# Expert products of an MoE stage as fp32 matmuls on four 32-column strips, with the weights unsplit

## The diff under test

The weights are no longer split: the expert products are plain fp32 matmuls on weights as they were loaded. The 128 columns of the array are used as four strips of 32. Strips 0 to 2 hold the 80 rows (32, 32 and 16) against three quarters of the output columns, strip 3 holds the same rows one group at a time against the last quarter, so that four matmuls stand side by side. Gate and up are one product of 2048 columns (an entry of 1 MiB is one 128-row block of both), down one of 1024 (an entry is two blocks). Rows and hidden values are transposed in 32 x 32 blocks by VectorE. The three banks of gate and up alternate with three others, and down of an expert runs behind gate and up of the next one. The ring has 14 entries, six in the old slots and eight where the split weights were; 12 of them are loaded without waiting for the stored rows.

```diff
-            def product(E, m, out, ah, al):
-                low_done(pe, E, m)
-                wh, wl = w_h[m % NB], w_l[m % NB]
...
-                for k in range(4):
-                    c = c0 + k
-                    pe.matmul(out[0:SLOTS, :], ah[:, c, :], wh[:, k, :], start=(first and k == 0), stop=False)
-                    pe.matmul(out[0:SLOTS, :], ah[:, c, :], wl[:, k, :], start=False, stop=False)
-                    ins = pe.matmul(out[0:SLOTS, :], al[:, c, :], wh[:, k, :], start=False, stop=(last and k == 3))
+QUADS = ((0, 32), (32, 32), (64, CAP_S + CAP_P - 64))
+            def gate_up(E):
+                b0 = gu_banks(E)
+                pe.wait_ge(s["xin_ready"], 12 * (E + 1))
+                if E >= 2:
+                    pe.wait_ge(s["hid_ready"], 2 * (E - 1))
+                for k in range(KC):
+                    w = entry_wait(entry("gu", E, k))
+                    for i in range(3):
+                        o, n = QUADS[i]
+                        for g, m in QUADS:
+                            pe.matmul(bank[b0 + i][g:g + m, :], xin[E % 2][:, k, g:g + m], w[:, i * 512:(i + 1) * 512],
+                                      start=(k == 0), stop=(k == KC - 1))
+                        ins = pe.matmul(bank[b0 + i][96:96 + n, :], xin[E % 2][:, k, o:o + n], w[:, 3 * 512:4 * 512],
+                                        start=(k == 0), stop=(k == KC - 1))
+                    ins.then_inc(s["ent_done"], 1)
+            def down(E):
...
+                        for i in range(3):
+                            o, n = QUADS[i]
+                            out, at = bank[6 + i // 2], slice((i % 2) * 256, (i % 2 + 1) * 256)
...
+                            for g, m in QUADS:
+                                pe.matmul(out[g:g + m, at], hidT[E % 2][:, c, g:g + m], w[:, k, i * 256:(i + 1) * 256],
+                                          start=first, stop=last, skip_group_check=True)
+                            ins = pe.matmul(out[96:96 + n, at], hidT[E % 2][:, c, o:o + n], w[:, k, 3 * 256:4 * 256],
+                                            start=first, stop=last, skip_group_check=True)
-                for e in range(EXPERTS):
-                    expert(16 * L + e, e == EXPERTS - 1)
+                gate_up(EXPERTS * L)
+                for E in range(EXPERTS * L + 1, EXPERTS * (L + 1)):
+                    gate_up(E)
+                    down(E - 1)
+                down(EXPERTS * (L + 1) - 1)
```

```diff
+            def load_experts(L, before):
+                for i in range(ENTRIES):
+                    if i < len(before):
+                        for name, n in before[i]:
+                            sp.wait_ge(s[name], n)
+                    elif i >= NE:
+                        sp.wait_ge(s["ent_done"], ENTRIES * L + i - NE + 1)
+                    if i == HELD:
+                        sp.wait_ge(s["rows_stored"], 16 * NT * (L + 1))
+                    sp.dma_start(ents[i % NE], w_moe[L, i]).then_inc(ent_landed[i % NE], 16)
```

```diff
+            def turn_blocks(dst, src, done):
+                for o, _ in QUADS:
+                    for q in range(0, P, 32):
+                        V.transpose(dst[q:q + 32, :, o:o + 32],
+                                    src[o:o + 32, :].rearrange("p (k c) -> p k c", c=P)[:, :, q:q + 32]).then_inc(done, 1)
...
+                for i, (o, n) in enumerate(QUADS):
+                    V.tensor_copy(upc[o:o + n, :], bank[b0 + i][96:96 + n, :]).then_inc(s["up_copied"], 1)
```

More of the change, by code:

```diff
@@ L41 @@
 HALF = UNIT // 2
-NB = 4
-HALVES = 12
+ENT = 2 * D
+NE = 14
+QUADS = ((0, 32), (32, 32), (64, CAP_S + CAP_P - 64))
+COL96 = 96
 CONV_DVE = ((0,), (1,), (2, 3), (4, 5), (6, 7))
@@ L54, with expert_stream, entry, entry_landed @@
 U_PW2 = len(FIRST)
[L55 to L58, removed]
+U_SSD = U_PW2 + 2
+UNITS = U_SSD + 4 * GROUPS
+def expert_stream():
+    out = [("gu", 0, k) for k in range(KC)]
+    for e in range(1, EXPERTS):
+        out += [("gu", e, k) for k in range(KC)] + [("d", e - 1, j) for j in range(KC // 2)]
+    return out + [("d", EXPERTS - 1, j) for j in range(KC // 2)]
+STREAM = expert_stream()
+ENTRIES = len(STREAM)
+def entry(kind, E, k):
+    return ENTRIES * (E // EXPERTS) + STREAM.index((kind, E % EXPERTS, k))
+def entry_landed(n):
+    L, i = n // ENTRIES, n % ENTRIES
+    at = i % NE
+    return at, L * len(range(at, ENTRIES, NE)) + i // NE + 1
 SSD_UNITS = [("bc", 0), ("x", 0), ("z", 0), ("bc", 1), ("x", 1), ("out", 0), ("z", 1), ("bc", 2), ("x", 2), ("out", 1),
@@ L194, in build @@
         mrow = take("conv", 2, 512)
[L196 to L199, removed]
+        hid = tmp[:, :, :].rearrange("p a b -> p (a b)")
+        deep = [take("moe", ENT) for _ in range(NE - 2 * R)]
+        ents = [ring[i // 2 % R][:, (i % 2) * HALF:(i % 2 + 1) * HALF] for i in range(2, 2 * R + 2)] + deep
         xg = [take("moe", D) for _ in range(2)]
[L201 to L204, removed]
+        xin = [take("moe", KC, COL96) for _ in range(2)]
+        hidT = [take("moe", KC, COL96) for _ in range(2)]
+        upc = take("moe", 512)
         work = take("moe", TOK)
@@ L217, in build @@
         assert at["moe"] <= SCR, at["moe"]
-        row_at = [w_at + (NB - 1) * 2048, w_at + (NB - 1) * 2048 + D,
-                  w_at + (2 * NB - 1) * 2048, w_at + (2 * NB - 1) * 2048 + D, w_at + 2 * NB * 2048 + D]
-        rows = [scr[:, o:o + D] for o in row_at]
+        rows = [xg[0], xg[1], deep[-2][:, 0:D], deep[-2][:, D:2 * D], deep[-1][:, 0:D]]
+        HELD = NE - 2
         hT_flat = hT[:, :, :].rearrange("p a b -> p (a b)")
@@ L223, in build @@
         g80 = gate_bc[:, 0, :]
+        gq = gate_bc[:, 1, :]
         xs = take("ssd", NT, GC)
@@ L268, in wo_high @@
         def wo_high(g):
-            return wo_h if g < GROUPS - 1 else ring_low[U_MOE1 % R][:, :].rearrange("p (k n) -> p k n", n=D)
+            return wo_h if g < GROUPS - 1 else ring_low[UNITS % R][:, :].rearrange("p (k n) -> p k n", n=D)
         def tile_cols(t):
@@ L305, in build @@
         landed = [sem(f"slot_landed{i}") for i in range(R)]
-        half_landed = [[sem(f"half_landed{i}_{h}") for h in range(2)] for i in range(R)]
+        ent_landed = [sem(f"ent_landed{i}") for i in range(NE)]
         gathered = [sem(f"gathered{i}") for i in range(2)]
@@ L356, in turned, with gu_banks @@
             return bank[turn_pair(b, t)[k // 4]][:, (k % 4) * P:(k % 4 + 1) * P]
-        def in_moe(u):
-            return U_MOE0 <= u < U_SSD or u >= U_MOE1
         def whole(u):
[L363 to L371, removed]
+            return 16 * (u // R + 1)
+        def gu_banks(E):
+            return 3 * (E % 2)
         def glu(c, eng, step, gated, n_gated):
@@ L406, in used @@
                     return s["pw1_done"], 2 * (U_PW1.index(u) + 1)
-                if u < U_MOE0:
+                if u < U_SSD:
                     return s["f_mm"], NT * (u - U_PW2 + 1)
-                if U_SSD <= u < U_MOE1:
+                if U_SSD <= u < UNITS:
                     kind, g = SSD_UNITS[u - U_SSD]
@@ L413, in used @@
                 raise ValueError(u)
[L415 to L423, removed]
             def load(u):
                 j = u % R
[L427 to L437, removed]
-                sp.dma_start(ring[j][:, 0:w], w_stream[u, :, 0:w]).then_inc(landed[j], 16)
+                if U_SSD <= u < U_SSD + R:
+                    last = [n for n in range(ENTRIES) if n % NE in (2 * ((j - 1) % R), 2 * ((j - 1) % R) + 1)][-1]
+                    sp.wait_ge(s["ent_done"], last + 1)
+                else:
+                    sp.wait_ge(*used(u - R))
+                w = UNIT // 2 if u in U_PW1 or u >= U_SSD and SSD_UNITS[u - U_SSD][0] == "bc" else UNIT
+                sp.dma_start(ring[j][:, 0:w], w_stream[u, :, 0:w]).then_inc(landed[j], 16)
+            def load_experts(L, before):
[8 more added lines that the diff above has]
+                    sp.dma_start(ents[i % NE], w_moe[L, i]).then_inc(ent_landed[i % NE], 16)
             def x_reload():
@@ L447, in _ @@
             sp.dma_start(X[:, :, 512:D], x_in[:, :, 512:D]).then_inc(x_half[1], 16)
-            for u in range(U_PW1[0] + 1, U_SSD + R):
+            for u in range(U_PW1[0] + 1, U_SSD):
+                load(u)
+            load_experts(0, [[("ada_mm", 24)], [], [("f_mm", NT)], [], [("f_mm", 2 * NT)]])
+            for u in range(U_SSD, U_SSD + R):
                 load(u)
@@ L451, in _ @@
             x_reload()
-            for u in range(U_SSD + R, U_MOE1):
+            for u in range(U_SSD + R, UNITS):
                 load(u)
@@ L458, in _ @@
             sp.wait_ge(s["out_mm"], 2 * NT * GROUPS)
-            for u in range(U_MOE1, UNITS):
-                load(u)
+            load_experts(1, [[]] * (2 * R) + [[("out_added", 10 * GROUPS), ("st_out", 32 * GROUPS)]])
             sp.wait_ge(s["scattered"], 16 * EXPERTS * 2)
@@ L560, in turn @@
                 else:
-                    pe.wait_ge(s["out_ready"], 16 * b)
```

(215 more changed lines are left out.)

27 lines of the change are left out of this document (5 added, 22 removed).

## The program it belongs to

```python
def ec_moe(h, router_w, w_gate, w_up, w_down):
    cap = EC_CAPACITY_FACTOR * T // N_EXPERTS            # 64 and 16 rows
    aff = jax.nn.softmax((h @ router_w).astype(jnp.float32), axis=-1)
    gates, idx = lax.top_k(aff.T, cap)
    xin = h[idx]
    hid = jax.nn.silu(jnp.einsum("ecd,edf->ecf", xin, w_gate)) * jnp.einsum("ecd,edf->ecf", xin, w_up)
    out = jnp.einsum("ecf,efd->ecd", hid, w_down) * gates[..., None].astype(h.dtype)
    return jnp.zeros_like(h).at[idx.reshape(-1)].add(out.reshape(-1, h.shape[-1]))
```

## Where the time went without the edit

| What | Value |
|---|---|
| device time, median of 3 | 2258.68 us |
| profiled execution, span | 2255.8 us |
| TensorE busy | 2102.4 us (93%) |
| VectorE busy | 1840.3 us (82%), of it 869.4 us in the 384 w_l halves (L1803) |
| ScalarE busy | 1223.9 us (54%), of it 735.7 us in the 384 w_h halves (L1239) |
| fp32r products L695 to L697, gate and up | 3 x 1024 matmuls, 391 to 399 ns each |
| fp32r products L695 to L697, down | 3 x 512 matmuls, 392 to 401 ns each |
| VectorE on 128 x 640 fp32 (L1731) | 877 ns each |
| scatter (L1544) and gather (L1535) | 32 of each |

### One profiled run, no edit

How to read it: one execution, slowest core, us unless ns; L and a number is a source line. 1 busy time by engine, 2 the same in 40 slices (tenths; PEclk the granted TensorE clock), 3 DMA queues, 4 the chain that set the end, 5 groups by cost and what they waited for, 6 DMA issues and landing times.

```text
span 2255.8 us, 26472 instructions
## 1 busy us (share of the span) xinstructions
PE 2102.4 (93%) x10368; PEld 1469.6 (65%) x10368; DVE 1840.3 (82%) x2037; ACT 1223.9 (54%) x1536; POOL 318.2 (14%) x176
## 2 busy tenths in 40 slices
PE   6999688999999999988899999999979999999995
PEld 3554367566666666678697797886756666666663
DVE  1899976799999999967675684767879999999996
ACT  2221245577777777653544245244457676767774
POOL 1000004212112120000101101111142111111210
PEclk9999799999999999988999999999989999999997
DMA  7456612899999999923024123240469999999994
GB/s 296 168 221 271 292 38 84 336 397 393 390 374 385 383 373 391 348 93 112 1 94 103 44 80 74 94 86 18 168 248 400 377 374 395 374 381 393 370 381 145
DMA packets 85515, 560.85 MB, mean 249 GB/s; under 512 B 9360, under 2 KB 14496, under 8 KB 29456
## 3 DMA queue, kind: packets, MB, share of 16 engines
q1 hardware_dynamic: 71456, 508.88, 57.9%
q0 software_dynamic: 12496, 45.05, 7.9%
q10 hardware_dynamic: 1440, 5.24, 0.6%
HBM read 522.96 MB, written 36.18 MB: 248 GB/s over the span
## 4 chain that ended last, share of the span: by engine, by line
PE 64%; DVE 23%; DMA 5%; ACT 4%; issue 4%; ACTq 0%; SPq 0%; DVEq 0%; POOL 0%; POOLq 0%
PE bank L695 12%; PE bank L696 12%; PE bank L697 12%; DVE scr L1731 9%; DVE w_l L1803 7%; DMA ring<-w_stream 2%; PE bank L854 2%; PE bank L855 2%; PE bank L857 2%; ACT scr L1496 2%; PE bank L1068 2%; PE bank L1063 2%; PE bank L1064 2%; DMA z_rows<-hT,slot_i 1%; PE bank L986 1%
## 5 line engine op out<-in xcount | busy, mean ns | idle before, releaser
L1803 DVE TENSOR_TENSOR w_l<-ring,w_h 128x2048 fp32r<-128x2048 f32 x384 | 869.4, 2285 | 38.7 <-ACT w_h L1239 36.3
L1239 ACT ACTIVATE w_h<-ring 128x2048 fp32r<-128x2048 f32 x384 | 735.7, 1917 | 273.5 <-PE bank L697 260.3
L695 PE MATMUL bank<-w_h,xin_h 128*80 128x512 f32 x1024 | 408.3, 399 | 3.0 <-DVE xin_l L1823 1.8
L696 PE MATMUL bank<-w_l,xin_h 128*80 128x512 f32 x1024 | 403.6, 394 | 0.0
L697 PE MATMUL bank<-w_h,xin_l 128*80 128x512 f32 x1024 | 400.6, 391 | 0.0
L1544 POOL DMA_INDIRECT z_rows<-hT,slot_i x32 | 101.8, 3182 | 890.5 <-DVE hT L1834 890.5
L695 PEld LDWEIGHTS bank<-w_h,xin_h 128*80 128x80 f32 x1024 | 152.1, 148 | 93.9 <-DVE xin_l L1823 11.1
L695 PE MATMUL bank<-w_h,hidT_h 128*80 128x512 f32 x512 | 205.5, 401 | 6.8 <-DVE hidT_l L1817 6.8
L697 PEld LDWEIGHTS bank<-w_h,xin_l 128*80 128x80 f32 x1024 | 152.2, 149 | 86.1 <-issue 1.2
L696 PEld LDWEIGHTS bank<-w_l,xin_h 128*80 128x80 f32 x1024 | 152.4, 149 | 77.2 <-issue 1.1
L697 PE MATMUL bank<-w_h,hidT_l 128*80 128x512 f32 x512 | 201.0, 393 | 0.0
(11 more groups left out here) (296 smaller groups left out, 3340.6 us busy)
## 6 DMA issues: line engine op xcount, KB each, us to landing
ring<-w_stream SPq DMA_DIRECT2D x396, 1024.0 KB, 8.1
ring<-w_stream SPq DMA_DIRECT2D x38, 2048.0 KB, 9.8
X<-z_rows SPq DMA_DIRECT2D x15, 512.0 KB, 5.6
h_rows<-scr ACTq DMA_DIRECT2D x10, 512.0 KB, 2.7
z_rows<-X POOLq DMA_DIRECT2D x10, 512.0 KB, 18.2
ln_gb<-ln_rows POOLq DMA_DIRECT2D x3, 1024.0 KB, 16.1
X<-x_in SPq DMA_DIRECT2D x2, 1280.0 KB, 17.9
z_rows<-scr POOLq DMA_DIRECT2D x5, 512.0 KB, 2.9
```

What stands on the lines that cost most here:

```text
L695: pe.matmul(out[0:SLOTS, :], ah[:, c, :], wh[:, k, :], start=(first and k == 0), stop=False)
L696: pe.matmul(out[0:SLOTS, :], ah[:, c, :], wl[:, k, :], start=False, stop=False)
L1239: A(w_h[m % NB][:, :, :], src, ACT.Copy).then_inc(s["high_ready"], 1)
L1803: V.tensor_tensor(w_l[m % NB][:, :, :], src, w_h[m % NB][:, :, :].bitcast(F32), ALU.subtract)\
```

## A guess before measuring

The prediction took the DMA, at 34.8 us per expert, as the bound before and after: 2258.7 us, less 46 for the head start, plus 8 for transposes and evictions, gives 2221 us, 2192 to 2246 in eight cases of ten.

## Measured

The kernel now needs 3.4% less time.

The changed kernel takes 2180.11 us (median of 4 runs, 2177.86 to 2183.81) against 2258.52 us of the kernel before (median of 4 runs): a ratio of 0.9657, with a 95% interval of 0.9643 to 0.9671. It is 78 us faster, twice the 37.5 us that were forecast.

What follows compares the result with a forecast made beforehand.

Steps and rivals of the forecast that it cites:

- I read this as the DMA's own ceiling: Both expert stages: loads near 420 GB/s except dips, 2.9 us each, 34.8 us an expert, TensorE only a little below.
- The sum: Whole kernel: 2258.7 - 46 + 8 = 2221 us, with the DMA still costing 34.8 us per expert.
- The head start: Start of each layer's expert stage: 14 entries instead of 6 lie ready, 8 x 2.9 = 23 us a layer, 46 in both.
- TensorE's need of 31.0 us an expert: Expert products: gate and up 24 rounds of 0.86 us, down 24 of half the width, so TensorE is no longer the limit.
- The fear that 256 columns are too short to hide the weight loads: Down's matmuls: down takes twice its 10.3 us, an expert 41 us, time 2430 us or above; slower was given 0.12.
- The start: Before each layer's first product: VectorE's twelve block transposes, about 0.35 us each; with the end evictions some 4 us a layer.
- The five evictions at the end: End of each layer's expert stage: five small evictions, which with the twelve transposes cost some 4 us a layer.
- The other end of the range: Faster side: dips get shallower without the splitting traffic, TensorE becomes the limit, and the time ends near 2195 us.
- TensorE's 31.0 us becomes the limit: Expert stages: if DMA dips get shallower without splitting traffic, TensorE sets the pace and the time ends near 2195 us.
- the low end of the range: Whole kernel: 2192 us, the lower bound of the range 2192 to 2246 us given for eight cases of ten.

## Review

### Why the time fell twice as far as forecast

The main cause: before the change TensorE set the pace of an expert, 34.7 us, and the change lowered its own need to 31.0 us, after which the DMA, whose ceiling is about 33.3 us an expert and not 34.8, became the limit. The eight more entries that are loaded ahead carry TensorE at its own pace through about the first ten experts of a stage; after that it goes at the pace of the DMA. Two runs show the two limits. With half of the bytes loaded, the kernel before kept its 34.71 us an expert and its time (2255.94 against 2256.87 us); with half of the bytes loaded, the changed kernel went at 30.96 us an expert to the end of each stage and took 2148.96 us. The 78 us divide so, to within some 3 us:

| Step | Time | Shown by |
|---|---|---|
| before, held by TensorE | 2258 us | half the bytes change nothing |
| strips, unsplit weights, new order, ring of 6 entries, held by the DMA | 2215 us, -43 | the changed kernel with a ring of 6 instead of 14 takes 2215.0 us, its experts follow one another at 33.3 to 33.4 us |
| eight more entries in the ring, mostly as a head start | 2180 us, -35 | with those eight loaded only after the first entry is used, 29 of the 35 us are lost |

The first step is measured as one. Strips, unsplit weights and the new order of the products were not tried apart.

Point by point:

- "I read this as the DMA's own ceiling" is the step that failed: the prediction took 2.9 us a load, 34.8 us an expert, as the pace of the DMA, which the change would leave as it was. In the kernel before the DMA share was 1.01, almost three loads of 1 MiB were under way, and the rate had plateaus at 420 GB/s between dips. That was a queue kept nonempty by a consumer four per cent slower than it. With one of three products left out of the kernel before, the same loads ran at 401 GB/s, an expert at 33.2 to 33.3 us. The sum therefore lacked a term: 1.4 us for each of 32 experts, 45 us. The runs gave 48.9 us in the two stages with the ring of 6, and 43 us in the whole kernel.
- The chip's ceiling itself: the Trainium skill, page "DMA: Bandwidth & Descriptors", section "Specifications", gives 435 GB/s for the fabric and about 358 GB/s as the memory's limit for one core, which is half of what two cores have together. Here one core works alone: its plateaus of 419 to 424 GB/s and its mean of 401 GB/s lie under the first figure and above the second. The measurement decides.
- The head start was put at 8 x 2.9 = 23 us a layer, 46 in all, and measured 35. Layer 0 gave 20.2 us of it: with the ring of 6 its stage took 536.2 us, with 14 it took 516.0 us. In layer 1 the stage gained 15.4 us (532.9 to 517.5 us), and some of it was paid back before it began: the stores of the routed rows took up to 8.4 us to land behind the prefetch, where with the ring of 6 none took over 4.5 us, and from the first gather to the first product it was 14.4 us, not 9.7 us. The share of each of these I did not test, nor why the stage of layer 1 gained less than that of layer 0.
- TensorE's need of 31.0 us an expert was right (30.96 us measured): four fp32 matmuls of 512 columns on four strips take 0.86 us, of 256 columns 0.43 us. The page "TensorEngine Tiling (Array Packing)" of the Trainium skill, section "Key Properties" under "Tiling Modes", says that the strips work independently, weight loads included; the trace agrees, since the fourth weight load of a group starts 0.02 us after the first three and the matmuls do the same.
- The fear that 256 columns are too short to hide the weight loads, which would have cost 6.5 us an expert, was wrong: the groups leave 0.215 us apart, and four loads together take 0.13 us.
- The start was put at 0.35 us for each of twelve transposes on VectorE, 4.2 us, and they take 5.6 us (435 ns each, with gaps). In layer 0 they cost nothing in the end, because the transposes by TensorE with their splitting, 1.9 us, went away and the first gather landed after 4.2 us instead of 8.0 us: from the gather to the first product it is 10.0 us, and was 10.2 us. The five evictions at the end take 2.4 us, where the last one of before took 0.7 us.
- The other end of the range was miscounted. For "TensorE's 31.0 us becomes the limit" I wrote 2195 us; with my own numbers it is 32 x (34.8 - 31.0) = 122 us less and 8 us for starts and ends, near 2145 us, and the changed kernel with half of the bytes gave 2149 us. With that the low end of the range would have stood well below 2180 us.

### What to carry to other kernels

A DMA share of 1.0 and a steady three loads in flight do not show that the DMA is the limit; a consumer that is a few per cent slower leaves the same picture. Halve the bytes and look whether the period moves. The landing time is a hint if the ring has the same depth: with six 1 MiB loads it was 8 us with TensorE as the limit and 12.7 us with the DMA as the limit. With 14 entries it rose to 28 us while TensorE still set the pace, so a backlog alone does not name the limit. Where two limits lie within five per cent, a change that lifts one is worth the distance to the other, and a deeper ring filled in idle time is worth its entries once per stage, less what its prefetch takes from the small stores and gathers just before.

### What the runs showed of the hardware that was not expected

- Plain fp32 on four strips of 32 columns costs TensorE less here than three fp32r matmuls of 80 columns: 30.96 us an expert against 34.7, transposes in PSUM among the latter. In the kernel before the fp32r matmuls of 512 columns start every 0.23 us; an fp32 matmul of 512 columns takes 0.86 us on its strip, but four run side by side, and they cover the 2048 columns of an entry of gate and up for 80 rows in three such rounds, 2.58 us.
- GpSimd's scatter instruction depends on what VectorE does beside it. With one product left out of the kernel before, VectorE is busy for 191 of 200 us and most scatters take 7.6 or 10.5 us; when VectorE's subtraction is cut to 32 columns as well, and nothing else is changed, VectorE is busy for 44 of 200 us and a scatter takes 1.43 us. In the kernel before, with VectorE busy for 186 of 200 us, most take 3.3 us. The rate of the DMA was 401 GB/s in the first two alike. What holds GpSimd back was not tested.
